# 1/rms as a power on GpSimd in SBUF, in place of Ln and Exp on ScalarE in PSUM

### What does this kernel compute?

```python
def rmsnorm(x, g):
    xf = x.astype(jnp.float32)
    y = xf * lax.rsqrt(jnp.mean(xf * xf, axis=-1, keepdims=True) + RMS_EPS)
    return (y * g.astype(jnp.float32)).astype(x.dtype)

def run_trunk(...):
    for layer in range(DEPTH):
        x = x + 0.5 * swiglu(rmsnorm(x, g[0]), ...)
        h = rmsnorm(x, g[1])
        # even layer: one projection of h, windowed attention and a gated convolution, output projection
        # odd layer: causal mean pools of h over 2, 4, 8, 16 rows, minus h, through a linear per group
        x = x + mix
        x = x + 0.5 * swiglu(rmsnorm(x, g[2]), ...)
    return rmsnorm(x, final_gain), ...
```

### Which lines change?

ScalarE copies the mean of squares plus epsilon from PSUM to a new buffer `rs` in SBUF, GpSimd raises it there to the power of -1/2, and VectorE reads the result from SBUF. The loads of the Ln table ahead of use are dropped. The weight ring shrinks from 17024 to 14208 columns of bf16; its tiles have 2048, 1408 or 1024 columns.

```diff
-RB = 17024
+RB = 14208
+        self.rs = sb("rs", (4, SW), F32)
+        self.mhalf = sb("mhalf", (1,), F32)
+    def R(self, u):
+        return self.rs[:, (5, 6, 7, 1).index(u.i)]
 class ScalarE(Engine):
     def stat(self, nm, s, u, n):
-        key = (nm.g.i, nm.ni, s.idx)
-        r = M.bank[u.i][:, 0:s.n]
         self.wait_ge(S.sums, n)
-        self.e.activation(out=r, in_=r, func=AF.Ln, bias=EPS, scale=1.0).then_inc(S.ln.h, S.ln.tick(key))
-        self.wait_ge(S.ln, key)
-        self.e.activation(out=r, in_=r, func=AF.Exp, scale=-0.5).then_inc(S.r.h, S.r.tick(key))
+        self.e.activation(out=M.R(u)[:, 0:s.n], in_=M.bank[u.i][:, 0:s.n], func=AF.Identity, bias=EPS, scale=1.0).then_inc(S.ln.h, S.ln.tick((nm.g.i, nm.ni, s.idx)))
 class VectorE(Engine):
     # begin: + memset of mhalf to -0.5
     # h; y_out, pool_hist and sample_row likewise:
-        self.e.scalar_tensor_tensor(out=M.H(k, s.c0, s.c1), in0=M.X(s, k), scalar=M.cs(C_GAIN + nm.ni * 8 + k), in1=M.bank[u.i][:, 0:s.n],
+        self.e.scalar_tensor_tensor(out=M.H(k, s.c0, s.c1), in0=M.X(s, k), scalar=M.cs(C_GAIN + nm.ni * 8 + k), in1=M.R(u)[:, 0:s.n],
 class GpSimd(Engine):
+    def stat(self, nm, s, u, n):
+        M, S = self.M, self.S
+        key = (nm.g.i, nm.ni, s.idx)
+        r = M.R(u)[:, 0:s.n]
+        self.wait_ge(S.ln, key)
+        self.wait_ge(S.cset, "dmy")
+        self.e.tensor_tensor(out=r, in0=r, in1=M.mhalf[:, 0:1].broadcast_to([128, s.n]), op=ALU.pow).then_inc(S.r.h, S.r.tick(key))
 # ffn, before the down projection, and run, at the start:
-        self.preload(AF.Ln)
```

More of the change, by code:

```diff
@@ L653, in begin @@
         self.e.memset(M.onesD[:, :], 1.0 / 1024.0).then_inc(S.cset.h, S.cset.tick("ones"))
+        self.e.memset(M.mhalf[:, :], -0.5).then_inc(S.cset.h, S.cset.tick("mhalf"))
         self.e.memset(M.dmy[:, :], 1.0).then_inc(S.cset.h, S.cset.tick("dmy"))
@@ L715, in y_out @@
         self.wait_ge(S.r, (g.i, 6, s.idx))
-        self.e.scalar_tensor_tensor(out=out, in0=M.X(s, k), scalar=M.cs(C_GAIN + 48 + k), in1=M.bank[u.i][:, 0:s.n],
+        self.e.scalar_tensor_tensor(out=out, in0=M.X(s, k), scalar=M.cs(C_GAIN + 48 + k), in1=M.R(u)[:, 0:s.n],
                                     op0=ALU.mult, op1=ALU.mult).then_inc(S.yv.h, S.yv.tick((g.i, s.idx, k)))
@@ L888, in pool_hist @@
         self.wait_x(g, 4, s, k)
-        self.e.scalar_tensor_tensor(out=M.h1c[:, k], in0=M.X(s, k, e - 15, e), scalar=M.cs(C_GAIN + 32 + k), in1=M.bank[u.i][:, c],
+        self.e.scalar_tensor_tensor(out=M.h1c[:, k], in0=M.X(s, k, e - 15, e), scalar=M.cs(C_GAIN + 32 + k), in1=M.R(u)[:, c],
                                     op0=ALU.mult, op1=ALU.mult).then_inc(S.h1c.h, S.h1c.tick(k))
@@ L897, in sample_row @@
         self.e.scalar_tensor_tensor(out=M.hsx[:, k, 240:304], in0=M.X(s, k, c0, c1), scalar=M.cs(C_GAIN + 32 + k),
-                                    in1=M.bank[u.i][:, c0 - s.c0:c1 - s.c0], op0=ALU.mult, op1=ALU.mult).then_inc(S.hsx.h, S.hsx.tick(k))
+                                    in1=M.R(u)[:, c0 - s.c0:c1 - s.c0], op0=ALU.mult, op1=ALU.mult).then_inc(S.hsx.h, S.hsx.tick(k))
 class GpSimd(Engine):
+    def stat(self, nm, s, u, n):
[5 more added lines that the diff above has]
+        self.e.tensor_tensor(out=r, in0=r, in1=M.mhalf[:, 0:1].broadcast_to([128, s.n]), op=ALU.pow).then_inc(S.r.h, S.r.tick(key))
     def weight(self, t, src, off, n, gone, after):
```

### What does the profiler show before the change?

How to read it: one execution, slowest core, us unless ns; L and a number is a source line. 1 busy time by engine, 2 the same in 40 slices (tenths; PEclk the granted TensorE clock), 3 DMA queues, 4 the chain that set the end, 5 groups by cost and what they waited for, 6 DMA issues and landing times.

```text
span 2414.3 us, 42425 instructions; the slowest of 8 cores (2411.5 to 2414.3 us)
## 1 busy us (share of the span) xinstructions
PE 2324.4 (96%) x15519; PEld 1478.1 (61%) x15536; DVE 899.7 (37%) x1810; ACT 628.2 (26%) x1448; POOL 291.0 (12%) x513
## 2 busy tenths in 40 slices
PE   6999999999999997999999999989999999979998
PEld 3555655666666665666656665556666666656665
DVE  3222587522242226222432238762223322362224
ACT  4111154311121114212231114432111211151111
POOL 1001143000100000001000013400000001030000
PEclk9999999999999998999999999999999999989999
DMA  7538432444444442434564534354443544334442
GB/s 166 82 60 139 62 44 42 72 78 75 75 70 80 72 78 45 97 67 77 106 150 68 91 58 72 55 71 71 70 70 54 97 68 72 54 62 80 68 73 75
DMA packets 68408, 184.96 MB, mean 77 GB/s; under 512 B 9616, under 2 KB 18256, under 8 KB 67920
## 3 DMA queue, kind: packets, MB, share of 16 engines
q0 software_dynamic: 53568, 157.34, 40.5%
q1 hardware_dynamic: 14640, 24.90, 3.5%
HBM read 329.58 MB, written 11.99 MB: 141 GB/s over the span
## 4 chain that ended last, share of the span: by engine, by line
PE 85%; DVE 8%; issue 3%; ACT 2%; DMA 1%; DVEq 0%; ACTq 0%; SPq 0%; POOL 0%; POOLq 0%
PE ps_gupair L311 68%; PE ps_bk L311 17%; DVE sb_hT L708 2%; DVE sb_st L807 1%; DVE sb_rp L775 1%; DMA sb_wring<-wgu 1%; DVE sb_xs L882 1%; DMA sb_xs<-xin 0%; DVE sb_reg L833 0%; DVE sb_xs L716 0%; DVEq L281 0%; DVE sb_ovl L757 0%; DVE sb_xs L682 0%; ACT sb_sqr L533 0%; DVE sb_rp L771 0%
## 5 line engine op out<-in xcount | busy, mean ns | idle before, releaser
L311 PE MATMUL ps_gupair<-sb_hT,sb_wring 128*128 128x384 bf16 (+4 forms) x8688 | 1338.9, 317 | 8.7 <-DVE sb_hT L708 4.8
L311 PEld LDWEIGHTS ps_gupair<-sb_hT,sb_wring 128*128 128x128 bf16 x8688 | 852.6, 98 | 490.3 <-issue 21.8
L675 DVE TENSOR_TENSOR sb_ovl<-sb_rp,ps_gupair 128x384 bf16<-128x384 f32 (+4 forms) x528 | 279.2, 529 | 971.6 <-PE ps_gupair L311 967.2
L526 ACT ACTIVATE sb_rp<-ps_gupair 128x384 f32<-128x384 f32 (+4 forms) x528 | 248.2, 470 | 994.3 <-PE ps_gupair L311 994.0
L311 PE MATMUL ps_bk<-sb_ovl,sb_wring 128*128 128x384 bf16 (+4 forms) x2312 | 374.5, 315 | 2.0 <-DVE sb_xs L876 2.0
L311 PE MATMUL ps_gupair<-sb_ovl,sb_wring 128*128 128x384 bf16 (+4 forms) x2312 | 374.4, 315 | 1.1 <-DVE sb_xs L876 0.5
L311 PEld LDWEIGHTS ps_bk<-sb_ovl,sb_wring 128*128 128x128 bf16 x2312 | 226.1, 98 | 127.5 <-issue 3.2
L311 PEld LDWEIGHTS ps_gupair<-sb_ovl,sb_wring 128*128 128x128 bf16 x2312 | 226.1, 98 | 126.3 <-issue 1.7
L910 POOL DMA_DIRECT2D sb_wring<-wgu x176 | 93.6, 533 | 1208.8 <-PE ps_gupair L311 1068.3
L545 ACT ACTIVATE sb_rp<-sb_xs 128x384 f32<-128x384 f32 (+4 forms) x168 | 84.2, 501 | 430.5 <-DVE sb_xs L682 430.3
L708 DVE SCALAR_TENSOR_TENSOR sb_hT<-sb_xs,sb_cst,ps_bk 128x384 bf16<-128x384 f32 (+4 forms) x280 | 148.7, 584 | 28.7 <-ACT ps_bk L555 28.5
(11 more groups left out here) (122 smaller groups left out, 824.3 us busy)
## 6 DMA issues: line engine op xcount, KB each, us to landing
sb_wring<-wgu POOLq DMA_DIRECT2D x176, 512.0 KB, 5.9
sb_wring<-wd POOLq DMA_DIRECT2D x128, 352.0 KB, 5.4
sb_wring<-wmi POOLq DMA_DIRECT2D x46, 256.0 KB, 5.6
sb_wring<-wmo POOLq DMA_DIRECT2D x16, 256.0 KB, 4.5
sb_xs<-xin SPq DMA_DIRECT2D x4, 768.0 KB, 17.7
y_main<-sb_xs SPq DMA_DIRECT2D x8, 384.0 KB, 2.5
sb_xs<-xin SPq DMA_DIRECT2D x4, 400.0 KB, 7.7
sb_xs<-xin SPq DMA_DIRECT2D x1, 1536.0 KB, 6.3
```

What stands on the lines that cost most here:

```text
L311: return self.e.matmul(out, lhsT=lhsT, rhs=rhs, start=start, stop=stop)
L526: self.e.activation(out=M.rp[:, sl.i, 0:n], in_=M.bank[ug.i][:, 0:n], func=AF.Silu).then_inc(S.silu.h, S.silu.tick((g.i, f, j, s.idx)))
L675: self.e.tensor_tensor(out=M.aT[:, j, s.c0:s.c1], in0=M.rp[:, sl.i, 0:n], in1=M.bank[uu.i][:, 0:n], op=ALU.mult).then_inc(S.a.h, S.a.tick( ...
```

### How fast was the old version?

| | |
|---|---|
| median of 3 runs | 2416.18 us (2416.05 to 2417.04) |
| profiled execution, its own time | 2415.87 us |
| its span, slowest core | 2414.3 us |
| TensorE (PE) busy | 2324.4 us, 96% |
| VectorE (DVE) busy | 899.7 us, 37% |
| ScalarE (ACT) busy | 628.2 us, 26% |
| GpSimd (POOL) busy | 291.0 us, 12% |
| PSUM to 1/rms on ScalarE: Ln, Exp | 42 each, 0.46 us each |
| table loads on ScalarE | 1.28 us each |

### What was predicted before the run?

TensorE was taken to set the time over most of the span. From 2416 us, less 2.5 for table loads, plus 12 for the added step and 8 behind the sample rows: about 2434 us, between 2416 and 2500.

### Did it help?

Slower: a run takes 98.2% more time than it did.

The kernel after takes 4789.2 us against 2416.77 us before (median), 1.982 times as long (95% interval 1.977 to 1.987). The time is that of two undisturbed executions, 4789.20 and 4789.22 us; three of the five timed ones were disturbed and longer. The predicted 2434 us had the direction, and nothing of the size.

A forecast was written before the change was run, and what follows sets the result against it.

The forecast's parts named there:

- the price of pow: Pow on GpSimd, as a logarithm and an exponential, estimated at 2 to 4 us, replacing an Exp of 0.43 us.
- A case over 8 us: If pow takes over 8 us, every normalisation stalls VectorE and the time passes 2500 us; no chance of its own given.
- the upper bound: Top of the predicted range for the whole kernel, 2416 to 2500 us; slower was given 0.80.
- where a delay is paid: Where VectorE waits for the scale: end, middle, pool-stage normalisations, mixer ends; some six places at 2 us, 12 us.
- TensorE's 3.58 us rows: In the feed-forward layers, TensorE's rows of work, behind which the added GpSimd step should hide.
- GpSimd's program order in the second pool stage: Second pool stage, first normalisation: pow stands behind GpSimd's sample rows, so VectorE and later adds wait some 8 us more.
- the sample rows: GpSimd's work in the second pool stage until 2147.89 us, ahead of the first normalisation's pow in its order.
- The smaller ring: The weight ring still holds six of the largest tiles; no cost was put on shrinking it.
- The table load of 1.28 us at the start: ScalarE's load on the path at the start; removing it, and perhaps one more behind it, saves an estimated 2.5 us.
- taking Ln, Exp and their table loads away: ScalarE's work sits beside a full TensorE nearly everywhere, so removing it buys little there.

### Why was the prediction wrong?

**The main cause.** A pow on GpSimd costs 160 ns for each column, 61.5 us for 384, whatever the number of columns; 42 of them take 2424.1 us, and VectorE, which takes its work in program order, stood behind them for 2396.4 us. With a multiplication in its place, which leaves the power out, on the same operands and with the same waits, the step fell from 57.7 to 0.79 us and the kernel took 2425.96 us instead of 4789.2. So 2363 of the 2372 us belong to the pow alone, and under 1% to everything else in the change.

**The step that failed: the price of pow.** It was put at 2 to 4 us, scaled from GpSimd's adds (0.72 us each on at most 288 columns) on the thought that a logarithm and an exponential are a few such passes. It measured 61.5 us on 384 columns, 15 to 30 times that; no run shows how GpSimd makes a pow, so why it costs this much stays open. The scaling was sound for the family that it came from: a multiplication on the same columns took 0.82 us, 2.1 ns a column. The Trainium skill, in "GPSIMD Engine Reference", section 3.1, gives 4497 ns for an add of 2048 columns, 2.2 ns each, and the multiplication agrees. Nothing in the trace before had a pow in it, so the price was a guess, and the sum hung on it. A case over 8 us, in which every normalisation stalls VectorE, was named with a time past 2500 us, and it is the one that came; the upper bound was put at 2500 us all the same, at the edge of that case and not within it.

**The step that failed as well: where a delay is paid.** The added step was to be paid in some six places at 2 us, 12 us in all, and to vanish behind TensorE's 3.58 us rows in the feed-forward layers. (The places that were listed are at least eight: the end, the middle, four in the pool stages and the ends of the mixers.) With four multiplications in place of pow, a step of 4.1 us, the kernel took 2505.49 us, 79.5 us more than with one: 1.9 us at each of 42 norms. In the traces some 28 us of it come at the ends of the feed-forward layers, which were put at nothing, and some 45 us at the other norms. At the end of such a layer the products of x with 1/rms stand in VectorE's program ahead of the last residual adds, and the next sum of squares needs those, so a delay of some 3 us already comes through. At the upper end of the forecast's own price for pow, then, the time would have been near 2500 us, not 2434.

**What held.** GpSimd's program order in the second pool stage: some 8 us were forecast for the norm that stands behind the sample rows. With the multiplication in place of pow VectorE started on it 7.0 us later than before (2147.31 against 2140.34 us, with ScalarE's step on the sum of squares begun 0.55 us earlier). TensorE lost 9.2 to 10.9 us in that stage on each of the eight cores, more than the 8.8 us that this kernel lost in all. The smaller ring was given no cost and has none: alone it took 2417.52 us, ratio 1.0002 (0.9991 to 1.0013).

**What came in another place.** The table load of 1.28 us at the start, with perhaps one more behind it, was to give back an estimated 2.5 us. With the multiplication it is gone from the chain, and yet the same matmul there starts at 40.82 instead of 40.95 us: the weight tile landed 1.1 us later (31.40 instead of 30.30 us), and the matmuls behind it, which TensorE then does without a pause from 31.54 to 38.42 us, took the place of the table loads in the chain. How the start would go with that tile on time was not tried. At the ends of the feed-forward layers, where taking Ln, Exp and their table loads away was to buy little, TensorE gained 2.3 to 2.8 us in all, on each of the eight cores. That the size was met is luck; whether the table loads or the shorter step on ScalarE gave it was not separated.

### What carries over to other kernels?

An operation that no trace at hand contains has no price, and a neighbour's price doesn't give it one: on this chip a pow on GpSimd costs some 75 times a multiplication on the same engine, so measure one instruction of the new kind before building 42 into a program. Then read what stands behind the wait, not only who needs the result: engines work in program order, and the products that nobody needed yet held up adds that TensorE did. Work moved to an idle engine also joins that engine's own order, as with the sample rows.

### What did the runs show that was not expected?

- pow on GpSimd runs at 160 ns a column (51.34 us for 320, 61.55 us for 384, 41.15 us for 256), where a multiplication with the same operands runs at 2.1 ns.
- TensorE is slow for a moment after a long stop. After a wait of 61.77 us ten matmuls on 384 columns started 0.32 us apart, against 0.16 us in the 22 that took 3.58 us: half speed, with a granted clock of 0.50 from 2232.0 to 2235.5 us, the lower of its two levels, 1.2 GHz against 2.4. The granted clock of the stretch with the wait was 0.57, and that of the whole run 0.757 against 0.989 before. Over the span TensorE was busy 2401.9 us for the work that took 2324.4 before. Even so the kernel with pow took only 2363.2 us longer than the one with the multiplication, while its GpSimd steps were 2391.1 us longer (2424.1 against 33.0): each wait hides a little work, as the row that TensorE still did at 2166.72 us.
- The weight DMAs that GpSimd issues stood behind each pow as well, and this cost nothing: TensorE waited 0.3 us in all for the feed-forward tiles in the kernel after, 2.4 us before. While it stood still it used no weights.
